# In the second layer, the first feed-forward product goes tile by tile, and the first tile's low parts move ahead of the second tile's norm

## The chip, the cores and the metric

The kernel runs on one core of one Trainium2 chip. The metric is the device time of one execution in microseconds, the median of several runs. A core has five engines that run their own instruction streams and meet at semaphores: TensorE (PE; its weight loads are shown apart, as PEld), VectorE (DVE), ScalarE (ACT), GpSimd (POOL) and SyncE (SP, which here issues the loads from memory).

## The reference, cut to what matters

The whole program is a mixer block with 32 experts and then two transformer layers over 256 positions of 1024 features. The change is in the second of these two layers, between its mixing product and its feed-forward part:

```
sub = concatenate([mix, mem_out]) @ w_mix_out[i]
x = layer_norm(ALPHA * x + sub, ln_mix_g[i], ln_mix_b[i])
g, u = split(x @ w_ffn_in[i])
x = layer_norm(ALPHA * x + (silu(g) * u) @ w_ffn_out[i], ln_ffn_g[i], ln_ffn_b[i])
```

## The kernel before, in words

The 256 positions are two tiles of 128 rows (t = 0 and 1). Matrix products run in a reduced fp32 type, and to keep accuracy both operands are split into a high part (a cast, on ACT) and a low part (the rest, a subtraction on DVE). A product is then hi x hi plus the two mixed terms.

Weights arrive in slots of 128 x 2048 by loads that SP issues (L301, shown at L311). A slot holds two units of 128 x 1024, and each unit is split by ACT (`split_high`, L328) and DVE (`split_low`, L333) into one of four unit buffers. A unit's split waits until the unit four earlier has been used by PE. SP reloads a slot when its last unit's low part is there.

The order is written out as a list of jobs. PE takes the jobs in list order; ACT and DVE follow one common sequence (`sequence`, L229), in which the split of unit u + 4 stands behind the job that uses unit u. A `pair` job with `apart` set (here `pr1`, the second half of the mixing product) runs all its four units for tile 0 and then again for tile 1. Its `ahead` (L189, set at L1832) says how many of the next product's units are split ahead of the second tile's job: one before the change; the others come behind the jobs that follow.

The jobs around the change, in this order:

- `pr0`, `pr1`: the mixing product's halves of 512 columns, for both tiles (`natural`, L342; matmuls at L364 to L366). DVE adds the residual (L2155), takes statistics (L2157) and, behind `pr1` of a tile, runs `norm` (L2041): aggregate (L2043), variance plus epsilon (L2044), a pass over the tile (L2045), reciprocal of the root (L2048) and the output pass in two halves (L2052). The root comes from ACT (`take_root`, L1925).
- `yT00`, `yT01`, `yT10`, `yT11`: PE transposes the normed tile t in two halves of four 128 x 128 blocks (L2215). ACT casts each half into the high parts (L1951), DVE subtracts for the low parts (L2100). Both parts stand in one buffer `both`, [partition, block, high or low, position].
- `fg0`, `fu0`, `fg1`, ...: the feed-forward product, 256 output columns (two units) each. `twin` (L386) takes the weights as the stationary operand and multiplies a block's high and low parts in one matmul of 512 columns (L396), and the weights' low part with the high part in one of 256 (L395, or L398 for the first block). Eight blocks per unit. `fg0` waits until all four `yT` jobs are through (L2288).

`keep_busy` (L437, matmuls at L441) issues n fp32 matmuls of 256 columns whose result nobody reads; each shows as two records. The table `short` (L2184) says ahead of which jobs: in the second layer five ahead of `yT10` and three ahead of `fg0`.

Of the kernel before, what the change touches and what calls it, by code (L numbers as in the profile page):

```python
# [15 lines left out]
P = 128  # L16
S = 256
T = S // P
# [252 lines left out]
class Stream:  # L271
# [17 lines left out]
    def wait_freed(self, eng, name):  # L289

        job = self.jobs.by_name[name]
        eng.wait_ge(self.freed[job.by], job.freed)
# [93 lines left out]
    def twin(self, pe, job, banks, both):  # L386


        for a, u in enumerate(job.units):
            pe.wait_ge(self.lo_ready, u + 1)  # L390
            for k in range(KC):
                hi, lo = (b[:, u % BUFFERS, P * k:P * k + P] for b in (self.high, self.low))
                out = banks[:, N * a:N * a + N]
                if k:
                    self.nc.tensor.matmul(out[:, 0:S], lo, both[:, k, 0], start=False, stop=False)  # L395
                last = self.nc.tensor.matmul(out, hi, both[:, k].rearrange("p h s -> p (h s)"), start=k == 0, stop=k == KC - 1)  # L396
                if k == 0:
                    self.nc.tensor.matmul(out[:, 0:S], lo, both[:, k, 0], start=False, stop=False)  # L398
            last.then_inc(self.full if u == job.units[-1] else self.part, 1)


class Chain:
# [1317 lines left out]
def layer(nc, M, A, i, out=None):  # L1720
# [108 lines left out]
                some()  # L1829
        assert not fill  # L1830
    for half in range(2):
        jobs.pair(f"pr{half}", "dve", jobs.rows(A["w_mix_out_2"][i], N * half), apart=half == 1, ahead=1 if i else 3)  # L1832
    if i == 0:

        jobs.add("km1", "act", jobs.wide(w_kv[1], 0))
# [11 lines left out]
    with ctx:  # L1847
# [15 lines left out]
        squares = free(arena, 6144, T, D)  # L1863
        max_ready, exp_ready, probs_ready, x_ready, out_done = sem("max_ready"), sem("exp_ready"), sem("probs_ready"), sem("x_ready"), sem("out_done")
        block = ctx.enter_context(nc.Block())

        def two_banks(job):
            return M["psum"][:, N * job.bank:N * job.bank + 2 * N].rearrange("p (a h s) -> p a h s", a=2, h=2)
# [50 lines left out]
        def _(act):  # L1919
# [7 lines left out]
            def final_roots():  # L1927
# [3 lines left out]
                act.wait_ge(mean_ready, 1)  # L1931
                nc.scalar.activation(rstd, rstd, ACT.Sqrt).then_inc(fin_root_ready, 1)

            def second_half(job, dst):

                act.wait_ge(full, job.index + 1)
                nc.scalar.copy(dst.rearrange("p (a s) -> p a s", a=2), two_banks(job)[:, :, 1, :]).then_inc(half_ready, 1)

            for what, job in jobs.sequence():
# [5 lines left out]
                if name == "km0":  # L1945
                    final_roots()
                if job.hi:

                    act.wait_ge(full, job.index + 1)
                    dst, src = two_parts(job, b, xh)  # L1950
                    nc.scalar.copy(dst, src).then_inc(xh_ready, 1)  # L1951
                    continue
                if name.startswith("fg"):
                    n = int(name[2:])
# [32 lines left out]
                    continue  # L1987
                if job.by != "act":
                    if name.startswith("pr1t") or name.startswith("fo1t"):
                        take_root(int(name[4]))  # L1990
                    continue
                act.wait_ge(full, job.index + 1)
# [26 lines left out]
        def _(dve):  # L2019
# [45 lines left out]

            twins = [0]

            def halves_of(job, dst):

                twins[0] += 1  # L2070
                dve.wait_ge(half_ready, twins[0])
                dst = dst.rearrange("p (a s) -> p a s", a=2)
                nc.vector.tensor_tensor(dst, dst, two_banks(job)[:, :, 0, :], ALU.add).then_inc(freed_by_dve, 1)
# [7 lines left out]
            for what, job in jobs.sequence():  # L2081
# [11 lines left out]
                if name == "pr0t0":  # L2093
                    dve.wait_ge(rows_here, 64)
                if job.hi:

                    dve.wait_ge(full, job.index + 1)
                    dve.wait_ge(xh_ready, job.hi)
                    dst, src = two_parts(job, b, xl)
                    nc.vector.tensor_tensor(dst, src, two_parts(job, b, xh)[0].bitcast(FP32), ALU.subtract).then_inc(freed_by_dve, 1)  # L2100
                    if name[:2] == "ao" and int(name[2:]) + 1 < len(units) and int(name[2:]) + 1 not in divided_at.values():
                        divide(int(name[2:]) + 1)
                    continue
# [33 lines left out]
                if name.startswith("wsT"):  # L2137
                    n = int(name[3])
                    nc.vector.tensor_tensor(wsT[:, 4 * n:4 * n + 4, :], b.rearrange("p (g s) -> p g s", g=4), upto.unsqueeze(1).to_broadcast([P, 4, P]), ALU.mult).then_inc(freed_by_dve, 1)
                elif name == "bsT":  # L2140
                    nc.vector.tensor_copy(bsT, b[:, 0:HEADS]).then_inc(freed_by_dve, 1)
                elif name.startswith("sv"):

                    n = int(name[2])
                    wait_freed(dve, "bsT")
                    wait_freed(dve, "un1t1")
                    for j in range(4):
                        g = 4 * n + j
                        cols = u_nat[:, :, DH * g:DH * g + DH]
                        last = nc.vector.scalar_tensor_tensor(cols, b.rearrange("p (g c d) -> p g c d", g=4, c=T)[:, j], bsT[:, g:g + 1], cols, ALU.add, ALU.mult)  # L2150
                    last.then_inc(freed_by_dve, 1)
                elif name[:2] in ("pr", "fo"):
                    half, t = int(name[2]), int(name[4])
                    cols = x_sb[:, t, N * half:N * half + N]
                    nc.vector.scalar_tensor_tensor(cols, cols, ALPHA, b, ALU.mult, ALU.add).then_inc(freed_by_dve, 1)  # L2155
                    dve.wait_ge(freed_by_dve, job.freed)
                    step.mark(nc.vector.bn_stats(stats[:, t, half, :], cols))  # L2157
                    if half:
                        step.sync()
                        r = 0 if name[0] == "p" else 2  # L2160
                        norm(t, 2, x_sb[:, t, :], rows[:, r, :], rows[:, r + 1, :], x_ready)
                elif name.startswith("fu"):
                    n = int(name[2:])
                    halves_of(job, hid[:, n % 2, :])
                    wait_freed(dve, name)
                    dve.wait_ge(silu_ready, n + 1)
                    nc.vector.tensor_tensor(hid[:, n % 2, :], silu[:, n % 2, :], hid[:, n % 2, :], ALU.mult).then_inc(hid_ready, 1)
                    if n:
                        hidden_low(n - 1)
                    if n == F2 // WIDE - 1:  # L2170
                        hidden_low(n)

        @block.tensor
        def _(pe):
# [6 lines left out]


            early = f"pT{len(units) - 1}:0" if i else None
            short = {"qm": 5, "ao7": 1, "yT10": 5, "fg0": 3} if i else {"km0": 5, "wsT0": 5, "pT1:0": 5, "pr0t0": 3}  # L2184

            for job in jobs.list:
                name, b = job.name, bank[job.bank]
# [8 lines left out]
                if name == "pr0t0" and early:  # L2196
                    keep_busy(nc, M, bank[jobs.by_name["ao6"].bank], 1)
                    wait_freed(pe, f"ao{len(units) - 1}")
                    pair_of(job, CAT, part=slice(2, None))
                    continue  # L2200
                stream.start(pe, job)
                if job.before is None and job.bank < BANKS // 2 and i == 0:

# [82 lines left out]
                            last = nc.tensor.transpose(b[:, S * a + P * t:S * a + P * t + P], u_nat[:, t, P * (2 * n + a):P * (2 * n + a) + P], ident)  # L2286
                elif name[:2] in ("fg", "fu"):
                    wait_freed(pe, "yT11")  # L2288
                    stream.twin(pe, job, M["psum"][:, N * job.bank:N * job.bank + 2 * N], both)
                    continue  # L2290
                elif name.startswith("pr"):
# [75 lines left out]
```

## Time and profile before

| what | us |
|---|---|
| median of 3 runs | 1936.26 |
| lowest and highest of them | 1935.84, 1937.94 |
| the profiled execution's own time | 1933.58 |
| its span in the trace | 1931.8 |
| PE busy in the span | 1829.5 |
| DVE busy | 768.8 |
| ACT busy | 606.1 |

The profile is one execution of the program, so its spans and starts belong to an execution of 1933.58 us. Busy time is the time that at least one instruction of the engine was under way. Matmuls overlap one another: a row of x matmuls has a duration from the first start to the last end, and a single one's duration is longer than the distance to the next. In a timeline the first number is the start, the second the duration. In brackets stands the idle time of the engine before the row, and what ended it.

### The profile page before, as it was taken

How to read it: one execution, taken by the hardware profiler on the slowest of the kernel's cores; microseconds unless marked ns; L12 is line 12 of the kernel's file. 1: busy time of each engine (PE TensorE's matmuls, PEld its weight loads, DVE VectorE, ACT ScalarE, POOL GpSimd, SP SyncE). 2: the span in 40 equal slices, each digit the busy share in tenths (PEclk: the TensorE clock that was granted, in tenths of full speed). 3: DMA queues.
4: the chain of work that ended last, by engine and by line, in shares of the span. 5: the costliest groups of instructions: out<-in, count | busy, mean ns of one | idle time of the engine just before them, and what ended most of it. 6: DMA issues, size and time to landing. Idle time of an engine off the chain costs nothing. (4 is left out here: it accounts for less than half of the span.)

```text
span 1931.8 us, 24362 instructions
## 1 busy us (share of the span) xinstructions
PE 1829.5 (95%) x9810; PEld 1168.2 (60%) x9810; DVE 768.8 (40%) x1127; ACT 606.1 (31%) x958; POOL 17.5 (1%) x34
## 2 busy tenths in 40 slices
PE   6999999999999999999999999999999999999998
PEld 5799888743333333333333333337888888878886
DVE  5867654411111111111111111115676656666665
ACT  4444556311111110111110111104655544545552
POOL 1000001000000000000000000000000000000000
PEclk7999999999999999999999999999999999999999
DMA  9976755499999999999999999996355556335552
GB/s 336 323 248 234 241 175 179 174 429 432 429 430 432 430 430 431 431 430 430 430 431 429 432 431 429 430 421 245 132 175 184 187 174 215 113 109 194 181 181 98
DMA packets 155401, 592.36 MB, mean 307 GB/s; under 512 B 6704, under 2 KB 85744, under 8 KB 128833
## 3 DMA queue, kind: packets, MB, share of 16 engines
q1 hardware_dynamic: 152672, 582.38, 76.5%
q0 software_dynamic: 2656, 8.98, 1.4%
q8 instruction: 51, 0.84, 0.2%
q14 instruction: 22, 0.17, 0.0%
HBM read 590.26 MB, written 1.07 MB: 306 GB/s over the span
## 5 line engine op out<-in xcount | busy, mean ns | idle before, releaser
L1620 PE MATMUL psum<-shared,expert_arena 128*64 128x512 f32 x1536 | 341.7, 596 | 23.5 <-DMA shared<-in_w_mlp_dram 23.5
L1496 DVE TENSOR_SCALAR expert_arena<-psum 128x512 f32<-128x512 f32 x32 | 22.1, 691 | 583.0 <-PE psum L1620 583.0
L1620 PEld LDWEIGHTS psum<-shared,expert_arena 128*64 128x64 f32 x1536 | 105.4, 137 | 243.4 <-issue 198.5
L396 PE MATMUL psum<-layer_x_parts,layer_w_hi 128*128 128x512 f32 x704 | 240.5, 396 | 0.4 <-DVE layer_x_parts L2100 0.4
L1395 ACT ACTIVATE expert_arena<-expert_arena 128x512 f32<-128x512 f32 x32 | 20.1, 629 | 561.7 <-DVE expert_arena L1496 561.7
L395 PE MATMUL psum<-layer_x_parts,layer_w_lo 128*128 128x256 f32 x616 | 171.8, 279 | 0.0
L333 DVE TENSOR_TENSOR mixer_w_lo<-mixer_ring,mixer_w_hi 128x1024 fp32r<-128x1024 f32 x96 | 116.3, 1222 | 98.5 <-ACT mixer_w_hi L328 98.4
L333 DVE TENSOR_TENSOR layer_w_lo<-slots_ahead,layer_w_hi 128x1024 fp32r<-128x1024 f32 x96 | 116.6, 1224 | 85.3 <-ACT layer_w_hi L328 85.3
L328 ACT CAST mixer_w_hi<-mixer_ring 128x1024 fp32r<-128x1024 f32 x96 | 99.9, 1048 | 152.3 <-PE psum L366 87.6
L364 PE MATMUL psum<-layer_w_hi,layer_x_parts 128*128 128x512 f32 (+1 forms) x384 | 138.6, 361 | 2.5 <-DVE layer_w_lo L333 1.6
L396 PEld LDWEIGHTS psum<-layer_x_parts,layer_w_hi 128*128 128x128 f32 x704 | 125.8, 188 | 24.6 <-DVE layer_x_parts L2100 0.8
L365 PE MATMUL psum<-layer_w_lo,layer_x_parts 128*128 128x512 f32 (+1 forms) x384 | 137.6, 358 | 0.0
L366 PE MATMUL psum<-layer_w_hi,layer_x_parts 128*128 128x512 f32 (+1 forms) x384 | 137.5, 358 | 0.0
L328 ACT CAST layer_w_hi<-slots_ahead 128x1024 fp32r<-128x1024 f32 x96 | 99.6, 1050 | 98.8 <-PE psum L366 54.1
L1620 PE MATMUL psum<-expert_ring,expert_arena 128*64 128x512 f32 x512 | 115.9, 595 | 14.2 <-DMA expert_ring<-in_w_mlp_dram 14.2
L364 PE MATMUL psum<-mixer_w_hi,mixer_x_hi 128*128 128x512 f32 (+1 forms) x320 | 120.0, 375 | 4.6 <-ACT mixer_mid L781 1.8
L395 PEld LDWEIGHTS psum<-layer_x_parts,layer_w_lo 128*128 128x128 f32 x616 | 116.1, 189 | 4.0
L365 PE MATMUL psum<-mixer_w_lo,mixer_x_hi 128*128 128x512 f32 (+1 forms) x320 | 118.5, 370 | 0.0
L366 PE MATMUL psum<-mixer_w_hi,mixer_x_lo 128*128 128x512 f32 (+1 forms) x320 | 118.4, 370 | 0.0
L1640 PE MATMUL psum<-expert_ring,expert_arena 128*64 128x512 f32 x512 | 113.4, 595 | 0.0
L1620 PEld LDWEIGHTS psum<-expert_ring,expert_arena 128*64 128x64 f32 x512 | 35.6, 137 | 91.1 <-issue 62.2
L1604 PE MATMUL psum<-expert_arena 128*128 128x128 f32 x512 | 68.8, 288 | 14.5 <-ACT expert_arena L1389 14.4
(310 smaller groups left out, 2684.6 us busy)
## 6 DMA issues: line engine op xcount, KB each, us to landing
shared<-in_w_mlp_dram SPq DMA_DIRECT2D x98, 2048.0 KB, 22.1
expert_ring<-in_w_mlp_dram SPq DMA_DIRECT2D x64, 2048.0 KB, 25.4
mixer_ring<-in_w_in_dram SPq DMA_DIRECT2D x38, 1024.0 KB, 5.9
slots_ahead<-in_w_mlp_dram SPq DMA_DIRECT2D x15, 2048.0 KB, 25.7
mixer_ring<-in_w_ada_dram SPq DMA_DIRECT2D x24, 1024.0 KB, 6.0
slots_ahead<-in_w_ffn_in_dram SPq DMA_DIRECT2D x21, 1024.0 KB, 5.0
memory_kv<-in_w_mlp_dram SPq DMA_DIRECT2D x15, 1024.0 KB, 24.7
kept<-in_w_mlp_dram SPq DMA_DIRECT2D x15, 1024.0 KB, 26.7
```

The source lines that it names most:

```text
L328: self.nc.scalar.copy(hi, raw).then_inc(self.hi_ready, 1)
L333: self.nc.vector.tensor_tensor(lo, raw, hi.bitcast(FP32), ALU.subtract).then_inc(self.lo_ready, 1)
L364: self.nc.tensor.matmul(outs[t], xh[:, k, s], hi, start=k == 0, stop=False)
L365: self.nc.tensor.matmul(outs[t], xh[:, k, s], lo, start=False, stop=False)
L366: last = self.nc.tensor.matmul(outs[t], xl[:, k, s], hi, start=False, stop=k == total - 1)
L395: self.nc.tensor.matmul(out[:, 0:S], lo, both[:, k, 0], start=False, stop=False)
L396: last = self.nc.tensor.matmul(out, hi, both[:, k].rearrange("p h s -> p (h s)"), start=k == 0, stop=k == KC - 1)
L1395: nc.scalar.activation(sig, glu, ACT.Sigmoid, scale=SWISH).then_inc(sig_ready, 1)
L1496: nc.vector.tensor_scalar(glu, both[:, :, 0], LIMIT, None, ALU.min).then_inc(glu_ready, 1)
L1604: last = nc.tensor.matmul(bank[BG][:, P * k:P * k + P], hn[:, t, at:at + 2 * P - 1:2], pick[:, t].rearrange("p j s -> p (j s)"), start=t = ...
L1620: last = nc.tensor.matmul(U[CAP * h:CAP * h + CAP, N * n:N * n + N], xg[:, k, j, :], expert_slot(M, k // 2)[:, at:at + N], start=False, st ...
L1640: last = nc.tensor.matmul(bank[BY][CAP * h:CAP * h + CAP, :], aT[:, k % 4, CAP * (k // 4):CAP * (k // 4) + CAP], rows[k % 4][:, N * h:N * ...
```

## The change

The unit count `ahead` of `pr1` becomes two in the second layer, so that both of `fg0`'s units are split before the second tile's residual sum. The high and low parts of `yT00` and `yT01` are taken inside the job `pr1t1`: on ACT ahead of the second tile's root, on DVE between its statistics and its aggregate. `fg0` is computed by a new function, `twin_tile`, once for each tile: the first pass stands ahead of `yT10`'s transposes and waits for `yT01`'s low part, the second at `fg0`'s own place. In it the low matmul has 128 moving columns and the high matmul 2 x 128. The fill ahead of `yT10` and `fg0` goes, and one fill matmul stands ahead of `yT00`.

```diff
--- before.py
+++ after.py
@@ -397,6 +397,24 @@
                 if k == 0:
                     self.nc.tensor.matmul(out[:, 0:S], lo, both[:, k, 0], start=False, stop=False)
             last.then_inc(self.full if u == job.units[-1] else self.part, 1)
+
+
+    def twin_tile(self, pe, job, banks, both, t):
+
+
+        cols = slice(P * t, P * t + P)
+        for a, u in enumerate(job.units):
+            pe.wait_ge(self.lo_ready, u + 1)
+            out = banks[:, N * a:N * a + N].rearrange("p (h s) -> p h s", h=2)
+            for k in range(KC):
+                hi, lo = (b[:, u % BUFFERS, P * k:P * k + P] for b in (self.high, self.low))
+                if k:
+                    self.nc.tensor.matmul(out[:, 0, cols], lo, both[:, k, 0, cols], start=False, stop=False)
+                last = self.nc.tensor.matmul(out[:, :, cols], hi, both[:, k, :, cols], start=k == 0, stop=k == KC - 1)
+                if k == 0:
+                    self.nc.tensor.matmul(out[:, 0, cols], lo, both[:, k, 0, cols], start=False, stop=False)
+            if t == T - 1:
+                last.then_inc(self.full if u == job.units[-1] else self.part, 1)
 
 
 class Chain:
@@ -1829,7 +1847,7 @@
                 some()
         assert not fill
     for half in range(2):
-        jobs.pair(f"pr{half}", "dve", jobs.rows(A["w_mix_out_2"][i], N * half), apart=half == 1, ahead=1 if i else 3)
+        jobs.pair(f"pr{half}", "dve", jobs.rows(A["w_mix_out_2"][i], N * half), apart=half == 1, ahead=2 if i else 3)
     if i == 0:
 
         jobs.add("km1", "act", jobs.wide(w_kv[1], 0))
@@ -1864,6 +1882,8 @@
         max_ready, exp_ready, probs_ready, x_ready, out_done = sem("max_ready"), sem("exp_ready"), sem("probs_ready"), sem("x_ready"), sem("out_done")
         block = ctx.enter_context(nc.Block())
 
+        ahead_of_norm = ("yT00", "yT01") if i else ()
+
         def two_banks(job):
             return M["psum"][:, N * job.bank:N * job.bank + 2 * N].rearrange("p (a h s) -> p a h s", a=2, h=2)
 
@@ -1931,6 +1951,12 @@
                 act.wait_ge(mean_ready, 1)
                 nc.scalar.activation(rstd, rstd, ACT.Sqrt).then_inc(fin_root_ready, 1)
 
+            def take_high(job):
+
+                act.wait_ge(full, job.index + 1)
+                dst, src = two_parts(job, bank[job.bank], xh)
+                nc.scalar.copy(dst, src).then_inc(xh_ready, 1)
+
             def second_half(job, dst):
 
                 act.wait_ge(full, job.index + 1)
@@ -1945,10 +1971,8 @@
                 if name == "km0":
                     final_roots()
                 if job.hi:
-
-                    act.wait_ge(full, job.index + 1)
-                    dst, src = two_parts(job, b, xh)
-                    nc.scalar.copy(dst, src).then_inc(xh_ready, 1)
+                    if name not in ahead_of_norm:
+                        take_high(job)
                     continue
                 if name.startswith("fg"):
                     n = int(name[2:])
@@ -1987,6 +2011,9 @@
                     continue
                 if job.by != "act":
                     if name.startswith("pr1t") or name.startswith("fo1t"):
+                        if name == "pr1t1":
+                            for early in ahead_of_norm:
+                                take_high(jobs.by_name[early])
                         take_root(int(name[4]))
                     continue
                 act.wait_ge(full, job.index + 1)
@@ -2065,6 +2092,12 @@
 
             twins = [0]
 
+            def take_low(job):
+                dve.wait_ge(full, job.index + 1)
+                dve.wait_ge(xh_ready, job.hi)
+                dst, src = two_parts(job, bank[job.bank], xl)
+                nc.vector.tensor_tensor(dst, src, two_parts(job, bank[job.bank], xh)[0].bitcast(FP32), ALU.subtract).then_inc(freed_by_dve, 1)
+
             def halves_of(job, dst):
 
                 twins[0] += 1
@@ -2093,11 +2126,8 @@
                 if name == "pr0t0":
                     dve.wait_ge(rows_here, 64)
                 if job.hi:
-
-                    dve.wait_ge(full, job.index + 1)
-                    dve.wait_ge(xh_ready, job.hi)
-                    dst, src = two_parts(job, b, xl)
-                    nc.vector.tensor_tensor(dst, src, two_parts(job, b, xh)[0].bitcast(FP32), ALU.subtract).then_inc(freed_by_dve, 1)
+                    if name not in ahead_of_norm:
+                        take_low(job)
                     if name[:2] == "ao" and int(name[2:]) + 1 < len(units) and int(name[2:]) + 1 not in divided_at.values():
                         divide(int(name[2:]) + 1)
                     continue
@@ -2156,6 +2186,9 @@
                     dve.wait_ge(freed_by_dve, job.freed)
                     step.mark(nc.vector.bn_stats(stats[:, t, half, :], cols))
                     if half:
+                        if name == "pr1t1":
+                            for early in ahead_of_norm:
+                                take_low(jobs.by_name[early])
                         step.sync()
                         r = 0 if name[0] == "p" else 2
                         norm(t, 2, x_sb[:, t, :], rows[:, r, :], rows[:, r + 1, :], x_ready)
@@ -2181,7 +2214,7 @@
 
 
             early = f"pT{len(units) - 1}:0" if i else None
-            short = {"qm": 5, "ao7": 1, "yT10": 5, "fg0": 3} if i else {"km0": 5, "wsT0": 5, "pT1:0": 5, "pr0t0": 3}
+            short = {"qm": 5, "ao7": 1, "yT00": 1} if i else {"km0": 5, "wsT0": 5, "pT1:0": 5, "pr0t0": 3}
 
             for job in jobs.list:
                 name, b = job.name, bank[job.bank]
@@ -2198,6 +2231,13 @@
                     wait_freed(pe, f"ao{len(units) - 1}")
                     pair_of(job, CAT, part=slice(2, None))
                     continue
+                if name == "yT10" and i:
+
+                    wait_freed(pe, "yT01")
+                    for ahead in ("fg0",):
+                        twin = jobs.by_name[ahead]
+                        stream.start(pe, twin)
+                        stream.twin_tile(pe, twin, M["psum"][:, N * twin.bank:N * twin.bank + 2 * N], both, 0)
                 stream.start(pe, job)
                 if job.before is None and job.bank < BANKS // 2 and i == 0:
 
@@ -2286,6 +2326,9 @@
                             last = nc.tensor.transpose(b[:, S * a + P * t:S * a + P * t + P], u_nat[:, t, P * (2 * n + a):P * (2 * n + a) + P], ident)
                 elif name[:2] in ("fg", "fu"):
                     wait_freed(pe, "yT11")
+                    if name == "fg0" and i:
+                        stream.twin_tile(pe, job, M["psum"][:, N * job.bank:N * job.bank + 2 * N], both, 1)
+                        continue
                     stream.twin(pe, job, M["psum"][:, N * job.bank:N * job.bank + 2 * N], both)
                     continue
                 elif name.startswith("pr"):
```

## Rows read from the trace of the kernel before

**Rows 1.** The page, busy us, share of the span and instructions by engine.
```profile
PE 1829.5 (95%) x9810; PEld 1168.2 (60%) x9810; DVE 768.8 (40%) x1127; ACT 606.1 (31%) x958; POOL 17.5 (1%) x34
```

**Rows 2.** Busy time by window; then granted clock, DMA share and GB/s.
```profile
1733.50:1746.60 13.10, 11.51 (x65) 9.44 (x64) 11.94 (x17) 6.22 (x9) 0.00 (x0) 1.00 0.26 84
1746.60:1924.10 177.50, 177.50 (x937) 151.71 (x935) 109.03 (x117) 88.85 (x108) 0.00 (x0) 1.00 0.50 166
```

**Rows 3.** Timeline of PE at the join: start, duration, engine, line, operation.
```profile
1733.56 1.04 PE L2215 MATMUL psum<-common_consts,x_res 128*128 128x128 f32 x8
1734.43 2.32 PE L441 MATMUL psum<-common_consts 128*128 128x256 f32 x10
1737.88 1.38 PE L2215 MATMUL psum<-common_consts,x_res 128*128 128x128 f32 x8 [1.12 <-DVE x_res L2052]
1739.09 1.46 PE L441 MATMUL psum<-common_consts 128*128 128x256 f32 x6
1740.93 0.50 PE L396 MATMUL psum<-layer_x_parts,layer_w_hi 128*128 128x512 f32 x1 [0.38 <-DVE layer_x_parts L2100]
...
1741.38 0.28 PE L395 MATMUL psum<-layer_x_parts,layer_w_lo 128*128 128x256 f32 x1
1741.50 0.40 PE L396 MATMUL psum<-layer_x_parts,layer_w_hi 128*128 128x512 f32 x1
1741.74 0.28 PE L395 MATMUL psum<-layer_x_parts,layer_w_lo 128*128 128x256 f32 x1
...
1746.40 0.63 PE L396 MATMUL psum<-layer_x_parts,layer_w_hi 128*128 128x512 f32 x2
```

**Rows 4.** Timeline of DVE over the same stretch.
```profile
1732.79 1.22 DVE L333 TENSOR_TENSOR layer_w_lo<-shared,layer_w_hi 128x1024 fp32r<-128x1024 f32 x1
1733.93 0.68 DVE L2155 SCALAR_TENSOR_TENSOR x_res<-x_res,psum 128x512 f32<-128x512 f32 x1
1734.64 0.69 DVE L2157 BATCH_NORM_STATS2 small<-x_res 128x6 f32<-128x512 f32 x1
1735.37 0.21 DVE L2043 BATCH_NORM_AGGREGATE small<-small 128x2 f32<-128x12 f32 x1
...
1735.68 1.28 DVE L2045 SCALAR_TENSOR_TENSOR x_res<-x_res,small,base 128x1024 f32<-128x1024 f32 x1
...
1737.07 1.41 DVE L2052 SCALAR_TENSOR_TENSOR x_res<-x_res,small,base 128x512 f32<-128x512 f32 x2
1738.40 2.47 DVE L2100 TENSOR_TENSOR layer_x_parts<-psum,layer_x_parts 128x512 fp32r<-128x512 f32 x4
1740.86 1.23 DVE L333 TENSOR_TENSOR layer_w_lo<-shared,layer_w_hi 128x1024 fp32r<-128x1024 f32 x1
```

**Rows 5.** Timeline of ACT over the same stretch.
```profile
1730.30 1.03 ACT L328 CAST layer_w_hi<-shared 128x1024 fp32r<-128x1024 f32 x1
1735.80 0.20 ACT L1925 ACTIVATE small<-small 128x1 f32<-128x1 f32 x1 [4.46 <-DVE small L2044]
1735.91 1.05 ACT L1951 CAST layer_x_parts<-psum 128x512 fp32r<-128x512 f32 x2
1738.57 1.31 ACT L1951 CAST layer_x_parts<-psum 128x512 fp32r<-128x512 f32 x2 [1.61 <-PE psum L2215]
```

**Rows 6.** Timeline of PE elsewhere: narrow full-precision matmuls with full weight loads.
```profile
375.29 3.98 PE L1569 MATMUL psum<-kept,slots_ahead 128*128 128x32 f32 x32 [1.43 <-ACT slots_ahead L1372]
431.86 2.15 PE L1604 MATMUL psum<-expert_arena 128*128 128x128 f32 x16
```

**Rows 7.** Timeline of SP's queue: reloads of the slots of `fg0` and `fu0`.
```profile
1742.11 0.37 SPq L311 DMA_DIRECT2D shared<-in_w_ffn_in_dram  x1
1744.38 0.37 SPq L311 DMA_DIRECT2D kept<-in_w_ffn_in_dram  x1
```

**Rows 8.** Windows with PE idle or at the lower clock, columns as in rows 2.
```profile
1616.78:1618.24 1.46, 0.00 (x1) 0.03 (x1) 1.14 (x2) 0.00 (x0) 0.00 (x0) 1.00 0.00 0
317.35:320.69 3.34, 1.31 (x9) 0.94 (x9) 1.17 (x2) 3.18 (x10) 0.00 (x0) 0.99 0.39 70
320.69:323.90 3.21, 3.21 (x14) 3.03 (x14) 0.00 (x0) 0.27 (x1) 0.02 (x1) 0.50 0.65 254
```

## The prediction

> **What bounds the kernel now.** I read the page's busy shares first: TensorE (PE) is busy for 95% of the span [rows 1], so only what moves PE's own sequence can move the end. Then the windows on both sides of the change [rows 2]. From 1746.6 to 1924.1 us, from the second feed-forward product of the second layer to the last matmul, PE is busy for 177.50 of 177.50 us. Nothing in that stretch waits for VectorE (DVE), ScalarE (ACT) or a load. So if `fu0` starts x us earlier or later, the end moves by x, as long as that stretch stays full. In the 13.1 us before it PE is busy for 11.51 us, a good part of that with matmuls whose results nobody reads. The whole question is when `fu0`'s first matmul starts: 1746.63 us now (the second of the pair that begins at 1746.40, one spacing of 0.23 later [rows 3]).
>
> PE's timeline [rows 3] shows the join: the first tile's eight transposes at 1733.56, ten fill records, the second tile's transposes at 1737.88 behind a 1.12 us wait for the norm, six fill records, and `fg0` at 1740.93. DVE's [rows 4] shows who sets this. It is at work without a gap from the split of `fg0`'s first weight unit (1732.79) through the second tile's residual sum (1733.93), statistics, norm (1737.07) and the four low parts (1738.40, four in 2.47 us, 0.62 each, ending 1740.87). `fg0` starts 0.06 us behind the last of them. ACT [rows 5] has its casts done in time.
>
> **The change, part by part.** It works on this DVE chain, and I follow the four engines in turn.
>
> *DVE, ahead of the second norm.* The split of `fg0`'s second unit, now at 1740.86, behind the chain, goes ahead of the residual sum. It costs 1.14 us there (1732.79 to 1733.93 is that pitch). Its high part is there: ACT casts the first unit at 1730.30, and the second follows when PE has read unit 1 of `pr1` for the second tile, at about 1731. The sum then starts at 1735.07 instead of 1733.93, the statistics at 1735.78. The two low parts of tile 0 follow 0.73 later (the pitch behind the statistics now, 1734.64 to 1735.37), at 1736.51, and end at 1737.75. They don't wait: tile 0's transposes run on PE at about 1734.0, and ACT's casts follow 0.69 behind a group's first transpose (1737.88 to 1738.57), so both are done by about 1735.8. Those casts take ACT before the second tile's root, whose input is now not there before 1738, so nothing queues behind them. From the aggregate to the output pass is 1.70 us (1735.37 to 1737.07), so the output pass starts at 1739.45. The second norm is **2.4 us later** than now. That is the price.
>
> *PE, first half of `fg0`.* It waits for tile 0's low parts, 1737.75 plus 0.06. The cost of a tile pass rests on a shape the trace lacks: 128 moving columns in this operand type. Per step it has one low matmul of 128 columns and one high matmul of 256. Now a low matmul of 256 columns takes 0.12 and the high one of 512 takes 0.24 (1741.38, 1741.50, 1741.74 [rows 3]); so 256 columns: 0.12. For 128, the lower bound is half, 0.06, if columns alone count. The upper bound is that of a full-precision matmul of 128 columns, two records of the sixteen that take 2.15 us, 0.25 together [rows 6]. Between them I take 0.12, by the nearest row for what a narrow matmul costs behind a full weight load: matmuls of only 32 columns with 128x128 weights come one every 0.12 us (32 in 3.98) [rows 6]. The weights, not the columns, set that pace. So a step is 0.24, a pass of 16 steps 3.84 us, and **the two passes 7.7 us where the undivided product takes 5.70** (1740.93 to 1746.63). The pass of tile 0 ends at 1741.65.
>
> Here a rule of the Trainium skill can be weighed. TensorE: Matmul & The Clock Gate, section LDWEIGHTS, says that a weight load takes time by its columns alone, an estimate of 107 ns for 128; the trace agrees, with 0.12. It speaks against the change: by it halving the moving columns of the low matmuls saves nothing.
>
> *The second tile.* Its norm halves reach PE 0.81 after the output pass starts (1737.07 to 1737.88), at 1740.26 and about 1741.0, before PE is through. So the delayed norm is hidden by tile 0's pass, with 0.6 us to spare. The transposes run 1741.65 to 1742.7 (eight in 1.04), ACT's casts start 0.69 behind the first and take 1.05 for two [rows 5], to 1743.4; the last low part takes 0.68 more, to about 1744.1. Tile 1's pass ends 3.84 later, and `fu0` starts at **1747.9, 1.3 us later than now**.
>
> *Edits at nothing.* The removed fill (eight fp32 matmuls, sixteen records) stood in waits only; the new one, two records before tile 0's transposes (0.46), ends long before DVE comes for them. The weight splits of `fu0` follow on ACT and DVE behind tile 1's parts and finish at about 1745.7 and 1746.8, before PE wants them, from 1747.9 on; without that cover they would cost up to 1.2 us each. `fg0`'s slot comes free at 1735.2 instead of 1742.1, and SP issues its reload [rows 7] earlier; the next on its queue waits for `fu0`'s slot, which comes free some 2 us later than now (1744.38), long before its weights are wanted. Banks of `fg0` were `pr0`'s and are long free.
>
> *Sum.* 1.3 us on the profiled execution's 1933.58 gives 1934.9. The median of the runs shown is 1936.26, 2.7 above that execution; the same 1.3 gives **1937.5 us**. About 0.2%, 3.9 us, is what a measurement of this kernel can tell from no change, so this is no change.
>
> **The rivals.**
>
> *Columns alone.* If a low matmul of 128 columns takes 0.06, a pass is 16 x 0.18 = 2.9 us. Tile 0's ends at 1740.7; then the norm's second half (1741.0) sets the pace, tile 1 starts at 1743.25, `fu0` at 1746.15: 0.5 earlier, 1935.8. Against it stand the 32-column rows; for it, that those are another operand type. (The same page of the Trainium skill, section Back-to-back issue gap, gives 134 cycles for 128 columns against 262 for 256, for an isolated matmul; that estimate would mean this rival, and no row here shows it.)
>
> *The clock.* PE now has nothing between tile 0's transposes (ending 1735.06 with the new fill) and 1737.8, an idle time of 2.75 us; the fill that covers it today is gone. The longest idle after which this trace shows the clock at 1.00 among the rows read is 1.46 us. At 317.35 to 320.69 PE was busy for only 1.31 of 3.34 us, and then ran 3.21 us at 0.50, 1.2 GHz [rows 8]. Such a fall halves what PE does for 3.2 us, so it costs 1.6: `fu0` 2.9 later, 1939.2. A second fall in the wait before tile 1 (1742.7 to 1744.1) would make 4.5, 1940.8, slower. Against it: one idle time is not two, and matmuls stand on both sides. (The Trainium skill, same page, HAM oscillation, has idle PE gaps as what throws the clock back; the rows agree.)
>
> *Slower: narrow low matmuls at full-precision pace.* If the operand type loses its speed at 128 columns, each of 32 low matmuls costs 0.25 instead of 0.12: 4.1 us more, on the path in both passes, so 5.4 in all, 1941.7. It decides from 0.20 us per matmul on (0.08 x 32 = 2.6 over my sum). For it: this kernel's trace has no such matmul below 256 columns. Against it: the full-precision price comes as two records, and nothing says that this type would be split.
>
> *The change doesn't do what it says.* If DVE waits for tile 0's casts at 1736.5, the norm slips further; each us past 0.6 spare moves the end. ACT would have to be over a us late; little chance, and still within 3.9.
>
> **How the numbers follow.** My forecast 0.46; columns 0.10; one fall of the clock 0.26; two falls 0.05; full-precision pace 0.08; late casts 0.03; 0.02 for a gain that no row shows. Slower by over 0.2% are two falls and the full-precision pace, 0.13; faster only the last, 0.02; the rest, 0.85, is the same. The range goes from 1934.8 (columns, less 1.0, half of what lies between the lowest and the highest run shown) to 1940.6, just short of two falls; it leaves out some 0.17 (those two cases, and parts of others).
>
> **What would show it.** Right: DVE with three splits and two low parts ahead of the second aggregate, the output pass near 1739.5, PE idle from 1735 to 1737.8, `fg0` in two passes of 3.8 us, `fu0` near 1747.9, PE full from there on. Steps of 0.18 or 0.37 instead of 0.24 mean the first or third rival; a granted clock of 0.50 between 1737 and 1745 means the second. I am wrong if PE waits in the feed-forward loop, or if `fu0` starts before 1745.

## The result, and the profile after

The changed kernel took 1939.49 us (median of 20 runs, 1936.83 to 1943.46); the kernel before, run beside it on the same chip, took 1934.28 (20 runs, 1931.88 to 1937.96). The ratio is 1.0025, with a 95% interval of 1.0019 to 1.0031: slower, by 4.8 us (the two medians differ by 5.2). The time lies inside the predicted range, but by luck: the three runs that the prediction started from lay high, 1936.26 against 1934.28. Counted from its own start, the range allowed at most 4.3 us more than before (1940.6 - 1936.26), and 4.8 is more. The size does not lie where I put most of the chance either: by the 0.2% that I had set, this is "slower", to which I gave 0.13.

The profiled execution of the changed kernel took 1940.03 us. First the page's busy line, against [rows 1]:

```profile
PE 1837.8 (95%) x9828; PEld 1177.2 (61%) x9828; DVE 768.8 (40%) x1127; ACT 607.0 (31%) x958; POOL 17.6 (1%) x34
```

Then the windows that answer to [rows 2]. I call the first one the **join** from here on: from the end of `pr1`'s last matmul (the start of the next record on PE) to `fu0`'s first matmul. Columns as there.

```profile
1736.92:1753.09 16.17, 11.65 (x83) 11.10 (x82) 11.19 (x17) 5.29 (x8) 0.00 (x0) 0.89 0.23 69
1753.09:1930.58 177.49, 177.49 (x937) 151.70 (x936) 109.73 (x118) 88.88 (x108) 0.00 (x0) 1.00 0.51 166
```

The join takes 16.17 us; before it took 13.07 (1733.56 to 1746.63 [rows 3]). So it is 3.10 longer. The stretch behind it is full of matmuls as before, 177.49 us against 177.50, so all of that reaches the end. The two profiled executions differ by 6.45 us; the other 3.36 lie ahead of `pr1`'s end (1736.92 against 1733.56), where the change gives PE nothing to do. In five profiled executions of the changed kernel that point lay between 1733.80 and 1736.92 (mean 1735.5), in the nine other kernels of this document between 1733.44 and 1736.67 (mean 1735.1). So 3.36 us is no more than one execution differs from another.

PE's timeline in the join, against [rows 3]; L459 is the fill, L2255 the transposes, L412, L413 and L415 the new passes:

```profile
1736.92 0.60 PE L459 MATMUL psum<-common_consts 128*128 128x256 f32 x2
1737.36 1.03 PE L2255 MATMUL psum<-common_consts,x_res 128*128 128x128 f32 x8
1741.08 0.38 PE L413 MATMUL psum<-layer_x_parts,layer_w_hi 128*128 128x256 f32 x1 [2.68 <-DVE layer_x_parts L2099]
...
1742.48 0.52 PE L413 MATMUL psum<-layer_x_parts,layer_w_hi 128*128 128x256 f32 x1
1742.80 0.31 PE L412 MATMUL psum<-layer_x_parts,layer_w_lo 128*128 128x128 f32 x1
1742.90 0.52 PE L413 MATMUL psum<-layer_x_parts,layer_w_hi 128*128 128x256 f32 x1
...
1746.44 1.04 PE L2255 MATMUL psum<-common_consts,x_res 128*128 128x128 f32 x8
1749.32 0.36 PE L413 MATMUL psum<-layer_x_parts,layer_w_hi 128*128 128x256 f32 x1 [1.83 <-DVE layer_x_parts L2099]
...
1750.08 0.22 PE L412 MATMUL psum<-layer_x_parts,layer_w_lo 128*128 128x128 f32 x1
1750.14 0.33 PE L413 MATMUL psum<-layer_x_parts,layer_w_hi 128*128 128x256 f32 x1
1750.31 0.22 PE L412 MATMUL psum<-layer_x_parts,layer_w_lo 128*128 128x128 f32 x1
...
1753.09 0.40 PE L396 MATMUL psum<-layer_x_parts,layer_w_hi 128*128 128x512 f32 x1
```

The two passes do the same work, but tile 0's takes 5.36 us (1741.08 to 1746.44) and tile 1's 3.77 (1749.32 to 1753.09). In tile 1's a step of a low and a high matmul is 0.23 (1750.08 to 1750.31); in tile 0's, in the stretch shown, 0.42 (1742.48 to 1742.90). The windows of the two waits and the two passes say why; the number behind the busy times is the granted clock:

```profile
1738.39:1741.08 2.69, 0.01 (x2) 0.00 (x1) 2.65 (x6) 0.68 (x2) 0.00 (x0) 1.00 0.44 123
1741.08:1746.44 5.36, 5.36 (x32) 5.36 (x33) 2.90 (x6) 0.20 (x1) 0.00 (x0) 0.68 0.38 134
1747.49:1749.32 1.83, 0.01 (x1) 0.04 (x1) 1.48 (x3) 1.83 (x4) 0.00 (x0) 1.00 0.00 0
1749.32:1753.09 3.77, 3.77 (x32) 3.77 (x33) 2.69 (x3) 1.78 (x2) 0.00 (x0) 1.00 0.13 16
```

Behind an idle time of 2.69 us the mean clock of tile 0's pass is 0.68: part of the pass ran at 0.50, 1.2 GHz. That costs 5.36 - 3.77 = 1.59 us, the price that the prediction's second rival gave to one fall. Without it the join would be 14.6 us (an estimate, 16.17 - 1.59), 1.5 over before.

DVE's timeline, against [rows 4]; L2185 is the residual sum, L2099 the low parts, L2079 the norm's output pass:

```profile
1736.16 2.35 DVE L333 TENSOR_TENSOR layer_w_lo<-shared,layer_w_hi 128x1024 fp32r<-128x1024 f32 x2
1738.43 0.68 DVE L2185 SCALAR_TENSOR_TENSOR x_res<-x_res,psum 128x512 f32<-128x512 f32 x1
1739.14 0.69 DVE L2187 BATCH_NORM_STATS2 small<-x_res 128x6 f32<-128x512 f32 x1
1739.75 1.27 DVE L2099 TENSOR_TENSOR layer_x_parts<-psum,layer_x_parts 128x512 fp32r<-128x512 f32 x2
1740.94 0.20 DVE L2070 BATCH_NORM_AGGREGATE small<-small 128x2 f32<-128x12 f32 x1
...
1742.63 1.42 DVE L2079 SCALAR_TENSOR_TENSOR x_res<-x_res,small,base 128x512 f32<-128x512 f32 x2
1747.77 1.29 DVE L2099 TENSOR_TENSOR layer_x_parts<-psum,layer_x_parts 128x512 fp32r<-128x512 f32 x2 [3.72 <-ACT layer_x_parts L1958]
```

Both splits and the low parts of tile 0 stand ahead of the aggregate. (The prediction's list of signs speaks of three splits; its sum has two, and two there are.) The output pass starts 5.71 us behind the end of `pr1` (1742.63 - 1736.92); before it was 3.51 (1737.07 - 1733.56). The second norm is 2.2 later, but its output is there at 1744.05, while PE is still in tile 0's pass (until 1746.44).

### The profile page after: what moved, and what is told of

It is laid out like the page before. It is cut to its first block and busy times, and to the rows that moved or that the text cites. A ratio compares the mean times of both kernels' runs of the same rounds, so it can differ in the third digit from the quotient of the medians.

```text
span 1938.2 us, 24400 instructions
## 1 busy us (share of the span) xinstructions
PE 1837.8 (95%) x9828; PEld 1177.2 (61%) x9828; DVE 768.8 (40%) x1127; ACT 607.0 (31%) x958; POOL 17.6 (1%) x34
## 5 line engine op out<-in xcount | busy, mean ns | idle before, releaser
L396 PE MATMUL psum<-layer_x_parts,layer_w_hi 128*128 128x512 f32 x688 | 234.9, 396 | 0.0
L395 PE MATMUL psum<-layer_x_parts,layer_w_lo 128*128 128x256 f32 x602 | 167.9, 279 | 0.0
L1622 PE MATMUL psum<-expert_arena 128*128 128x128 f32 x512 | 68.8, 288 | 14.6 <-ACT expert_arena L1407 14.5
```

The lines of the kernel that those rows point to most:

```text
L1622: last = nc.tensor.matmul(bank[BG][:, P * k:P * k + P], hn[:, t, at:at + 2 * P - 1:2], pick[:, t].rearrange("p j s -> p (j s)"), start=t = ...
```

## The experiments

Theory: the join is longer by some 1.4 us through two passes of narrow steps with a wait ahead of each, and by 1.6 us for each fall of the clock in those waits. Rival A: the clock falls more than once in most executions. Rival B: the code ahead of the join runs slower in each execution. All joins, measured as above:

| kernel | join, us | over before | ratio of the total |
|---|---|---|---|
| before | 13.07 | | |
| changed, five profiles | 16.17, 16.17, 19.30, 16.16, 16.15 | 3.1, once 6.2 | 1.0025, again 1.0019 |
| changed, with fill in the waits | 14.43 | 1.36 | 1.0009 |
| before, split ahead | 14.22 | 1.15 | 1.0008 |
| before, two passes | 14.87 | 1.80 | 1.0016 |
| before, low parts early | 13.94 | 0.87 | 1.0005 |
| before, without fill | 15.34 | 2.27 | 1.0007 |
| changed, one unit divided, fill | 13.05 | 0.0 | 1.0002 |
| high parts first | 12.59 | -0.48 | 0.9992 |

**The changed kernel again.** No edit. On record before the second profile:

> The changed kernel once more, for a second look at its clock. The join is taken from the end of pr1's last matmul (start of the next record on PE) to fu0's first matmul: 13.1 us before, 16.2 in the changed kernel, 1.6 of that by the clock at 0.50 in tile 0's pass. Theory (one fall, rest of the total by chance above the join): join 16.2 again if the clock falls once, 14.6 if it does not, ratio 1.0016 to 1.002. Rival A (the fall comes twice in most executions): join 17.8, ratio 1.0025. Rival B (the code ahead of the join runs slower in every execution of this kernel): join 16.2 or less, ratio 1.0025 or more.

Ratio 1.0019 (1.0008 to 1.0030), join 16.17 (1734.65 to 1750.82), one fall, tile 0's pass 5.36. So the fall is no accident of one profile. For the other three profiles:

> The changed kernel a third time, for its clock alone. Theory: one fall to 0.50 in or ahead of tile 0's pass, join 16.2 us. Rival A (a second fall, in the wait ahead of tile 1's pass, in some executions): join 17.8. No fall: join 14.6.

> The changed kernel a fourth time, for its clock: the falls seen so far gave joins of 16.2, 16.2 and 19.3 us. Theory: at least one fall again, join between 16.2 and 19.3.

> The changed kernel a fifth time, for its clock. Theory: at least one fall again, join between 16.2 and 19.3. A join of 14.4 to 14.6 would be an execution without a fall.

The fourth and fifth gave 16.16 and 16.15, with one fall each. The third gave 19.30 (1733.80 to 1753.10). Its windows of wait, pass, wait, pass:

```profile
1735.27:1737.96 2.69, 0.00 (x1) 0.00 (x1) 2.65 (x6) 0.67 (x2) 0.00 (x0) 1.00 0.50 137
1737.96:1744.90 6.94, 6.94 (x33) 6.94 (x34) 2.89 (x6) 0.20 (x1) 0.00 (x0) 0.51 0.29 98
1745.94:1747.77 1.83, 0.00 (x1) 0.03 (x1) 1.48 (x3) 1.83 (x4) 0.00 (x0) 1.00 0.00 0
1747.77:1753.10 5.33, 5.33 (x32) 5.33 (x33) 2.98 (x3) 1.77 (x2) 0.00 (x0) 0.68 0.38 126
```

Here tile 0's whole pass ran at the lower level, 6.94 us at 0.51, and after the second wait, of only 1.83 us, the clock fell again. So this join is longer than any value on record before it (17.8 at most): a second fall, and a first one that cost 3.2 us instead of 1.6. Rival A exists, in one profile of five, but not in most. The mean join of the five is 16.8 us, 3.7 over before. That lies at the lower end of the first interval (1.0019 is 3.7 us) and in the middle of the second. Rival B has nothing left to explain but the rest, about 1 us between 3.7 and the 4.8 of the first measurement. The traces show no slower code ahead of the join either: the end of `pr1` lies 0.3 us later in the mean, where single executions lie up to 3 us apart.

**Fill in the waits.** Cut to the two added lines; in the kernel, the wait for tile 0's low parts now stands behind the first of them.

```diff
+keep_busy(nc, M, bank[twin.bank], 5)                     # ahead of tile 0's pass
+keep_busy(nc, M, bank[jobs.by_name["fu0"].bank], 3)      # ahead of tile 1's pass
```

> The changed kernel with fill put back into its two waits: five fp32 matmuls of 256 columns ahead of tile 0's pass, three ahead of tile 1's. Theory: granted clock 1.00 throughout the join, both passes 3.8 us, join 14.6 us (1.5 over before), ratio 1.0008. Rival A: the same join, so ratio 1.0008 too, the fall of the total by 1.6 us or more being the clock's. Rival B: join 14.6 but ratio 1.0017 or more, since what is lost ahead of the join stays. If the clock was not what stretched tile 0's pass, it stays at 5.4 us and the join at 16.2.

The windows of the join and of both passes, and the second transposes:

```profile
1736.54:1750.97 14.43, 13.57 (x99) 12.36 (x98) 11.18 (x17) 5.29 (x8) 0.00 (x0) 1.00 0.24 77
1740.70:1744.51 3.81, 3.81 (x33) 3.81 (x34) 2.90 (x6) 0.20 (x1) 0.00 (x0) 1.00 0.50 172
1747.17:1750.97 3.80, 3.80 (x32) 3.80 (x33) 2.87 (x3) 1.99 (x2) 0.00 (x0) 1.00 0.05 12
...
1744.51 1.04 PE L2256 MATMUL psum<-common_consts,x_res 128*128 128x128 f32 x8
```

The clock stays at 1.00, both passes take 3.8 us, the join 14.43. The total, 1.0009 (1.0000 to 1.0018), comes down with it, which speaks against rival B, but doesn't exclude it: its 1.0017 lies just inside the interval. Eight matmuls whose results nobody reads are worth 1.7 us of the join (16.17 - 14.43) against four of the five profiles of the changed kernel.

**The early split alone.**

```diff
-... apart=half == 1, ahead=1 if i else 3)
+... apart=half == 1, ahead=2 if i else 3)
```

> The kernel before with one part of the change: both units of fg0 are split ahead of the second tile's residual sum (ahead=2). Theory: DVE's chain to the second norm is 1.14 us longer and nothing covers it, so join 14.2 us, ratio 1.0006. If ACT or PE set the join, it stays at 13.1, ratio 1.000.

PE's second transposes and `fg0`'s start:

```profile
1739.37 1.38 PE L2215 MATMUL psum<-common_consts,x_res 128*128 128x128 f32 x8 [2.26 <-DVE x_res L2052]
...
1742.43 0.50 PE L396 MATMUL psum<-layer_x_parts,layer_w_hi 128*128 128x512 f32 x1 [0.38 <-DVE layer_x_parts L2100]
```

And the window of the whole join:

```profile
1733.91:1748.13 14.22, 11.49 (x65) 9.45 (x64) 11.89 (x17) 5.28 (x8) 0.00 (x0) 1.00 0.40 128
```

The wait for the norm is 2.26 where it was 1.12 [rows 3]: the split's 1.14 us, to the hundredth. `fu0` starts at 1748.13, the join is 14.22. Ratio 1.0008 (0.9998 to 1.0017). Note the clock: it holds at 1.00 through the whole join, with an idle time of 2.26 us in it. Ahead of that idle time stand ten fill records, as in the kernel before; ahead of the 2.69 us of the changed kernel stand the transposes.

**Two passes alone.** With `twin_tile` as in the change:

```diff
+for t in range(T):
+    stream.twin_tile(pe, job, banks, both, t)      # in place of twin, at fg0's own place
```

> The kernel before with another part alone: fg0 in two passes, tile by tile, both at its own place behind all four low parts. Theory (weight loads set the pace of a step, 0.23 us): two passes of 3.77 instead of 5.70, join 14.9 us, ratio 1.001. Rival (columns alone, 0.06 for a low matmul and 0.11 for a high one): passes of 2.8, join 13.0, ratio 1.000.

The first record of tile 0's pass, the pair where the two passes meet, and the first record of `fu0`; then the window of both passes:

```profile
1742.77 0.39 PE L413 MATMUL psum<-layer_x_parts,layer_w_hi 128*128 128x256 f32 x1 [0.38 <-DVE layer_x_parts L2118]
...
1746.39 0.46 PE L413 MATMUL psum<-layer_x_parts,layer_w_hi 128*128 128x256 f32 x2
...
1750.26 0.40 PE L396 MATMUL psum<-layer_x_parts,layer_w_hi 128*128 128x512 f32 x1
...
1742.77:1750.26 7.49, 7.49 (x64) 7.49 (x65) 3.93 (x4) 2.83 (x3) 0.00 (x0) 1.00 0.72 238
```

The record at 1746.39 is a pair whose second member, about 0.12 later, opens tile 1's pass. From 1742.77 to 1750.26 are 7.49 us for both passes where the undivided product takes 5.70: 1.8 more, at full clock. Columns can't be the price, since both have the same number in all. The weight loads (PEld, the second of the busy times) fit it: they are under way for all of the 7.49 us, while in the stretch of undivided products behind `fu0` it is 151.71 of 177.50 [rows 2]. Ratio 1.0016 (1.0007 to 1.0025), more than the 1.001 forecast, but with that inside the interval.

**The low parts early, alone.** The two takes move into `pr1t1` as in the change; the split, the passes and the fill stay as before.

> The kernel before with one part of the change: tile 0's high and low parts are taken inside pr1t1, ahead of the second norm, nothing else. Theory: the second norm is 1.24 us later; but then only two low parts stand behind it instead of four, and the last of these waits for ACT's cast instead of for DVE, so fg0 starts 0.7 later than now: join 13.8 us, ratio 1.0004. If the two low parts simply change places, join 13.1; if all 1.24 is paid, 14.3.

DVE's last two low parts, ACT's casts for them, and PE's start of `fg0`:

```profile
1740.20 1.42 DVE L2099 TENSOR_TENSOR layer_x_parts<-psum,layer_x_parts 128x512 fp32r<-128x512 f32 x2 [0.77 <-PE psum L2248]
```

```profile
1739.52 1.31 ACT L1958 CAST layer_x_parts<-psum 128x512 fp32r<-128x512 f32 x2 [2.56 <-PE psum L2248]
```

```profile
1741.68 0.50 PE L396 MATMUL psum<-layer_x_parts,layer_w_hi 128*128 128x512 f32 x1 [0.18 <-DVE layer_x_parts L2099]
```

DVE now waits 0.77 us ahead of the second tile's low parts, which it never did before: the view names the transposes, but ACT's casts stand between, two in 1.31 us from 1739.52, and the two low parts end 0.8 behind them (1741.62). The join is 13.94 (1733.44 to 1747.38), 0.87 longer: two low parts fewer at the end, but what stands behind the norm now goes at the pace of the transposes and ACT's casts. Ratio 1.0005 (0.9995 to 1.0014).

**No fill, alone.**

```diff
-short = {"qm": 5, "ao7": 1, "yT10": 5, "fg0": 3} if i else ...
+short = {"qm": 5, "ao7": 1} if i else ...
```

> The kernel before with one part of the change: the fill ahead of yT10 and of fg0 is taken out, all else stays. Theory (the clock is what the missing fill costs, and it comes by chance once or more in an execution): the granted clock falls to 0.50 in fg0, join 14.7 us with one fall of 3.2 us, up to 18 if it stays low through fg0; ratio 1.001 to 1.002. If fill is not needed here: clock 1.00, join 13.1, ratio 1.000, and then the passes' own pattern of work is what lets the clock fall.

Windows of the wait for the norm, and of `fg0` up to 1750:

```profile
1736.39:1739.76 3.37, 0.00 (x0) 0.03 (x1) 3.23 (x8) 1.16 (x3) 0.00 (x0) 1.00 0.00 0
1743.09:1750.00 6.91, 6.91 (x29) 5.98 (x29) 4.17 (x4) 2.85 (x3) 0.00 (x0) 0.69 0.66 219
```

With nothing else changed the clock falls behind a wait of 3.37 us, and the join is 2.27 us longer in this one profile (`fu0` at 1750.69). So the narrow matmuls are not needed for a fall; missing fill can be enough. The total, 1.0007 (0.9998 to 1.0016), is under the 1.001 to 1.002 forecast and can't be told from that of the kernel before, so how often the clock falls in this kernel stays open.

**Only one unit divided, with fill.** Cut to the lines that divide:

```diff
-... ahead=2 if i else 3)
+... ahead=1 if i else 3)
 in twin_tile:
+if a and t == 0: continue          # second unit not in tile 0's pass
+if a: cols = slice(0, S)           # but undivided at fg0's place
```

Three fill matmuls stand ahead of the first pass and two ahead of the second.

> The changed kernel with only the first unit of fg0 divided: the second unit is split behind the low parts as before and multiplied undivided, with fill in both waits. Theory: the 1.14 us of the early split and half of the price of the narrow steps (0.9) go, and so does the fall of the clock: join 13.1 us, ratio 1.000. If the early split were not on the path: join 13.9 or more.

PE's starts of the first pass, the transposes, the second pass and `fu0`:

```profile
1738.51 0.38 PE L417 MATMUL psum<-layer_x_parts,layer_w_hi 128*128 128x256 f32 x1 [0.34 <-DVE layer_x_parts L2103]
...
1740.96 1.29 PE L2260 MATMUL psum<-common_consts,x_res 128*128 128x128 f32 x8 [0.34 <-DVE x_res L2083]
...
1743.72 0.39 PE L417 MATMUL psum<-layer_x_parts,layer_w_hi 128*128 128x256 f32 x1 [0.61 <-DVE layer_x_parts L2103]
...
1748.46 0.39 PE L396 MATMUL psum<-layer_x_parts,layer_w_hi 128*128 128x512 f32 x1
```

The join is 13.05, that of the kernel before, and the clock is 1.00 in it. What is won ahead of the norm is paid on DVE and in narrow steps, even at half the dose. Ratio 1.0002 (0.9993 to 1.0011).

**High parts first.** A version that takes nothing from DVE: only the high parts of tile 0 are used in the wait, which ACT casts. The split of `fg0`'s second unit and the low parts stay where they were before the change. The edit in short, not word for word:

```diff
+matmul(out[:, 0:P], hi, xh of tile 0)      # in the wait, first unit only
+matmul(out[:, 0:P], lo, xh of tile 0)
-matmul(out[:, 0:512], hi, ...), matmul(out[:, 0:256], lo, ...)
+matmul(out[:, P:512], hi, ...), matmul(out[:, P:256], lo, ...)      # at fg0's place, first unit
```

> Another use of the same wait, which takes nothing from DVE: ACT casts tile 0's high parts ahead of the second root as in the change, the low parts stay where they were, and PE multiplies tile 0's high parts by fg0's first unit (high and low weights, 16 matmuls of 128 columns) in the wait for the second norm. At fg0's own place the first unit then has steps of 384 and 128 columns instead of 512 and 256. Theory: by the weight loads a step there is 0.23 instead of 0.35 us, so 0.9 us is saved and nothing added: join 12.1 us, ratio 0.9995. If the narrow low matmuls cost more than their weight load, or the pass delays the second transposes, join 13 or more.

One fill matmul stands ahead of the first pass, one ahead of `yT10` and three ahead of `fg0`. In this first form the fill ahead of `fg0` was written over the first pass's sums, so tile 0's part of the first unit was lost; the instructions and their order are those of the second form. Join 12.55, ratio 0.9999 (0.9990 to 1.0008). The second form:

> As the run before of the same name, with the three fill matmuls ahead of fg0 in the other bank of fg0, so that they leave the first pass's sums alone. Theory: the same times, join 12.55 us, 0.5 under the kernel before, clock 1.00; ratio 0.9997. If the place of the fill matters, join 13 or more.

PE's first pass and the fill behind it, the second pass, two of its steps, and `fu0`:

```profile
1737.72 0.33 PE L408 MATMUL psum<-layer_x_parts,layer_w_hi 128*128 128x128 f32 x1 [0.29 <-ACT layer_x_parts L1966]
...
1739.56 0.65 PE L467 MATMUL psum<-common_consts 128*128 128x256 f32 x2
...
1743.34 0.44 PE L422 MATMUL psum<-layer_x_parts,layer_w_hi 128*128 128x384 f32 x1 [0.38 <-DVE layer_x_parts L2107]
...
1744.01 0.22 PE L421 MATMUL psum<-layer_x_parts,layer_w_lo 128*128 128x128 f32 x1
1744.07 0.39 PE L422 MATMUL psum<-layer_x_parts,layer_w_hi 128*128 128x384 f32 x1
1744.30 0.22 PE L421 MATMUL psum<-layer_x_parts,layer_w_lo 128*128 128x128 f32 x1
...
1748.55 0.39 PE L396 MATMUL psum<-layer_x_parts,layer_w_hi 128*128 128x512 f32 x1
```

The join is 12.59, with that of the first form the shortest of all, and 0.48 under the kernel before. The gain is half of what was expected of the first form: a step at `fg0`'s place is 0.29 us (1744.01 to 1744.30), not 0.23. The total, 0.9992 (0.9983 to 1.0001), can't be told from the kernel before, but it is clearly under the changed kernel.

## Why the prediction was right or wrong

**What bounds.** Right: PE is full behind `fu0` in both kernels, so the join is all that counts.

**DVE's chain.** Right. The second norm was to be 2.4 us later and was 2.2; the early split's 1.14 stood in its own run as 1.15 of join. That tile 0's pass hides the delay was right as well: in the run with fill, where the pass is 3.8 us long, the second transposes follow it without a wait (1744.51).

**The narrow steps.** Right: 0.24 was forecast for a step and 0.23 measured, 3.84 for a pass and 3.77 to 3.81 measured. The rival of columns alone (0.18) and that of full-precision pace (0.37) both fall by these rows. A likely reason for the last hundredth is in the row that I took 0.12 from: it wasn't at full clock to its end.

```profile
375.29:379.27 3.98, 3.98 (x33) 3.98 (x34) 1.64 (x7) 3.96 (x4) 0.00 (x0) 0.92 0.99 424
```

The trace agrees with the rule of the Trainium skill that I had weighed (TensorE: Matmul & The Clock Gate, section LDWEIGHTS, a load of 128 columns takes time by its columns): two loads to a step, 0.23 us.

**The sum without the clock.** Right: 1.3 us over before was forecast; 1.36 is what the changed kernel has with fill in its waits.

**The step that failed** is the sentence under the edits at nothing, that the removed fill "stood in waits only". It stood in waits, and it kept the clock there. I had named the cover in the second rival, with its price of 1.6 us per fall, but put the fall at 0.26 and at 0.05 for two. It came in five profiles of five, and in one of them PE was at the lower level through the whole first pass (3.2 us, twice the price) and again in the second. With fill in the same waits it didn't come in the one profile taken, and the join was 1.7 us shorter. The rows that I had leaned to a fall: the longest idle time read with the clock held was 1.46 us [rows 8], and the change leaves 2.69. I had also read the row of 32-column matmuls [rows 6] for its pace alone: it stands behind an idle time of only 1.43 us, and its mean clock of 0.92 (the window above) means that the clock fell in it. With one fall as the main case, +2.9, the forecast would have been 1939.2 from the same median, a ratio of 1.0015; the mean of the five joins gives 1.0019. The length of the idle time alone doesn't decide, though: 2.26 us held behind fill (the early split alone), and 1.83 us behind transposes held in four profiles and not in the fifth. (The same page of the Trainium skill, section HAM oscillation, has idle PE gaps as what throws the clock back; the five profiles agree.)

**What stays open.** The first measurement's 4.8 us is about 1 us more than the mean join explains; the lower end of its interval is 3.7. Executions with a low clock in both passes, as in the third profile, would account for the rest if they came more often in the timed runs than in the profiles; the other timed runs have no trace, so this wasn't shown. Each run with one part of the change has one profile, so none of them shows how often the clock falls. Nor were the runs with parts of the change precise enough to share out less than 1 us of their totals; their joins are what the argument rests on.

## What to carry to other kernels

Fill in a wait is part of what sets the time of the work behind it: before it is taken out, look up behind which idle times this kernel's own trace shows the clock held and behind which it fell, and what work stood ahead of each, and price the work behind the new wait at both levels. Splitting a product along its moving columns is only free while each matmul is longer than its weight load; here a low matmul of 128 columns was no cheaper to the step than one of 256, and the two passes cost 1.8 us more. Work brought forward on an engine that is itself the chain moves the chain: what filled the wait best was work that only idle engines had to prepare.

## What the runs showed of the hardware that was not expected

A low matmul of 128 columns is followed by the next record after 0.06 us, and the high one of 256 columns then takes 0.17 (1750.08, 1750.14, 1750.31), though 256 columns take 0.12 elsewhere [rows 3]: the pair pays for its two weight loads at its longer member. With 128 and 384 columns a step is 0.29 us (1744.01 to 1744.30): 0.06 more than the step of 128 and 256, as 128 more columns take (256 take 0.12 [rows 3]), so there the longer member is past its load and costs by its columns again.

That it is the weight load, and not a fixed price of each matmul, is what weights of another width speak for. The first pass of "High parts first" has sixteen matmuls of 128 moving columns with weights of 128 columns: 1.84 us (1737.72 to 1739.56), 0.115 each. In the kernel before, sixteen of 128 moving columns with weights of 64 take 1.15 with the last one's end, 0.07 each; they write alternate halves of the output's partitions, so they are a near row and not the same one:

```profile
1714.96 1.15 PE L2272 MATMUL psum<-shared 128*64 128x128 f32 x16 [0.29 <-ACT shared L2015]
```

And a dense stretch does not end a low clock at once: in the third profile PE was busy for 6.94 of 6.94 us in tile 0's pass at a mean clock of 0.51, while in the first 5.36 us of the same matmuls had a mean of 0.68.
